# Conditioning products moved between engines and places, and the core's normalisation rewritten, in a two-part transformer kernel

**Profiler page.** The page is one execution under the profiler, slowest core; times in us unless marked ns, Lnnn a source line. Parts: engine busy times, 40 slices in busy tenths (PEclk is TensorE's granted clock), DMA queues, the critical chain, the costliest instruction groups (busy, mean ns, idle before and its releaser), DMA issues. The chain is left out here.

```text
span 3347.4 us, 52941 instructions
## 1 busy us (share of the span) xinstructions
PE 2985.4 (89%) x23036; PEld 2344.1 (70%) x23036; DVE 1618.0 (48%) x2973; ACT 1068.8 (32%) x1711; POOL 320.8 (10%) x466
## 2 busy tenths in 40 slices
PE   6888887888899878879999789999899999898998
PEld 5766766433698743347787667787678877677998
DVE  5455555322444642246666447666533325335554
ACT  4334443211344421133222223222322224134443
POOL 0122221212000011200001000001000000000000
PEclk9889888899999889989999999999999999998999
DMA  6333333699766259954444114456222223203452
GB/s 255 110 139 111 114 127 135 238 413 415 283 241 227 98 224 415 415 212 164 176 157 169 46 63 176 170 183 221 95 87 101 91 73 126 76 13 126 176 181 97
DMA packets 113911, 580.73 MB, mean 173 GB/s; under 512 B 24080, under 2 KB 26640, under 8 KB 60688
## 3 DMA queue, kind: packets, MB, share of 16 engines
q1 hardware_dynamic: 66160, 449.96, 35.0%
q0 software_dynamic: 47520, 127.39, 11.0%
HBM read 670.58 MB, written 1.05 MB: 201 GB/s over the span
## 5 line engine op out<-in xcount | busy, mean ns | idle before, releaser
L356 PE MATMUL ps<-t,t 128*128 128x512 f32 (+1 forms) x3488 | 1222.4, 350 | 121.4 <-DVE t L561 53.3
L357 PE MATMUL ps<-t,t 128*128 128x512 f32 (+1 forms) x3488 | 1215.2, 348 | 0.0
L358 PE MATMUL ps<-t,t 128*128 128x512 f32 (+1 forms) x3488 | 1213.6, 348 | 0.0
L356 PEld LDWEIGHTS ps<-t,t 128*128 128x128 f32 x3488 | 671.1, 192 | 224.7 <-issue 59.3
L333 DVE TENSOR_TENSOR t<-t,t 128x1024 fp32r<-128x1024 f32 x448 | 547.2, 1232 | 526.5 <-ACT t L314 526.4
L358 PEld LDWEIGHTS ps<-t,t 128*128 128x128 f32 x3488 | 670.9, 192 | 86.4
L357 PEld LDWEIGHTS ps<-t,t 128*128 128x128 f32 x3488 | 672.0, 193 | 84.4
L314 ACT ACTIVATE t<-t 128x1024 fp32r<-128x1024 f32 x448 | 470.1, 1055 | 574.3 <-PE ps L358 565.4
L1497 PE MATMUL ps<-t,t 128*32 128x512 f32 x1504 | 226.3, 626 | 44.3 <-DMA t<-in_experts_dram,t 35.6
L1497 PEld LDWEIGHTS ps<-t,t 128*32 128x32 f32 x1504 | 57.9, 114 | 188.4 <-issue 111.9
L429 POOL TENSOR_TENSOR t<-t,t 128x256 f32<-128x256 f32 (+1 forms) x48 | 50.0, 1042 | 1189.6 <-ACT t L414 1189.5
(11 more groups left out here) (318 smaller groups left out, 2988.1 us busy)
## 6 DMA issues: line engine op xcount, KB each, us to landing
t<-in_wall_dram SPq DMA_DIRECT2D x221, 1024.0 KB
t<-in_experts_dram SPq DMA_DIRECT2D x192, 1024.0 KB
t<-in_wmod_dram POOLq DMA_DIRECT2D x112, 512.0 KB, 5.6
t<-in_wdot_dram POOLq DMA_DIRECT2D x112, 512.0 KB, 3.6
t<-in_wmod_dram SPq DMA_DIRECT2D x16, 512.0 KB, 14.0
t<-in_wall_dram SPq DMA_DIRECT2D x10, 512.0 KB
t<-in_lora_dram POOLq DMA_DIRECT2D x8, 512.0 KB, 3.7
t<-in_rcst_dram POOLq DMA_DIRECT2D x1, 1536.0 KB, 6.4
```

The source lines that it names most:

```text
L356: e.matmul(out, lh, rh, start=start, stop=False, **kw)
L357: e.matmul(out, lh, rl, start=False, stop=False, **kw)
L358: return e.matmul(out, ll, rh, start=False, stop=stop, **kw)
```

**Old kernel.**

| what | before |
|---|---|
| median of the runs | 3338.42 us |
| the profiled execution's own time, its span | 3349.2 us, 3347.4 us |
| busy over the span: TensorE, VectorE, ScalarE, Pool | 89%, 48%, 32%, 10% |
| core, about 138 to 560 us: busy in 170 to 560 us (390 us): TensorE, VectorE, ScalarE, Pool | 323.19, 218.27, 165.87, 84.86 us |
| attention's input, about 880 to 1104 us: busy in 880 to 1115 us (235 us): TensorE, VectorE, ScalarE, Pool | 228.35, 106.50, 95.77, 13.07 us |
| one dot on VectorE in the feed-forward stages | 1.22 us |
| centring of a half on VectorE (sum, mean, subtraction) | 0.41, 0.17, 0.43 us |

**Computes.**

```python
mod = silu(c) @ ada_w[i] + ada_b[i]              # two layers, 6 x 1024 each
mod2 = silu(c_2) @ w_mod_2[i] + b_mod_2[i]       # two layers, 9 x 1024 each, also for c_ctx_2
# RWKV-7, both directions z, after the recurrence gave y (256 tokens x 16 heads x 64):
mean = mean(y, -1); var = mean(square(y - mean), -1)
y = (y - mean) * rsqrt(var + 64e-5) * ln_w + ln_b
bonus = sum(r * k_dir * r_k, -1) * v
o = sum(g * (y + bonus), over z)
# the second mixer's input
qkv = h @ w_qkv                                  # 1024 x 9216
```

**Patch.** Four parts.

- The job on TensorE is cut to 24 halves (12 blocks). Blocks 12 to 14 become 48 dots on VectorE, one beside each query or key product of attention's input; block 15 joins the dots of the feed-forward stages, at higher rates (16 dots more). The expert stages lose their pair of steps, and their last two weight buffers open with the stage.
- In the core, the 20 halves of the job keep their number, but stand elsewhere: 6 steps at p = 0, 28 in the waits for the gram products and behind the second power, 6 in the last back part.
- The core turns the values by a matrix of twice the width, [I, I - 1/64], and takes the centred ones into the recurrence; the sum, mean and subtraction on VectorE go.
- The variance's root goes from ScalarE's Sqrt and VectorE's reciprocal to an addition and a power of -0.5 on Pool.

```diff
 class Mods:
-        self.halves = self.halves[:2 * Dots.FIRST]
+        self.halves = self.halves[:24]
 class Dots:
     def pool_step(self, e, w, s):
-        if self.last(s):
-            self.fetch(e, w, self.turns[s][0] + self.ROOMS)
+        if s >= self.lag and self.last(s - self.lag):
+            self.fetch(e, w, self.turns[s - self.lag][0] + len(self.rooms))
 class Net:
-        self.dots = Dots(self)
+        quarter = [self.mring[:, HW * x:HW * x + HW] for x in range(4)]
+        self.dots = [Dots(self, "attn", range(12, 15), quarter[0:2], [self.mtail, quarter[3]], quarter[2], 0),
+                     Dots(self, "ffn", range(15, 30), quarter[0:3], [self.mtail, quarter[3]], None, 1)]
 class Moe:
         for x in range(8, MORE):
-            net.more_room(x, net.mring[:, SW * (x - 8):SW * (x - 7)], len(net.slots) + x, key=("moe", layer, "mods room"))
+            net.more_room(x, net.mring[:, SW * (x - 8):SW * (x - 7)], len(net.slots) + x, stage=i)
...
-        net.bg_pe.go(e, w, 1, at=6)
-        net.sums.note(("moe", self.l, "mods room"))
...
-        net.bg_pe.go(e, w, 1, at=7)
...
-        net.bg_act.go(e, w, 2)
...
-        net.bg_dve.go(e, w, 2)
...
-        net.bg_pool.go(e, w, 2)
+        if self.l == 0:
+            for marks, key in self.mods_rooms:
+                w.wait_ge(*marks.of(key))
+            net.dots[0].pool_start(e, w)
 class RwkvCore:
     def pe_front(self, e, w, p, z, k):
-        elif k in (2, 4):
-            net.bg_pe.go(e, w, 1.25, at=4 * z)
+        elif p == 0 and (k in (1, 3) or (k == 4 and z == 0)):
+            net.bg_pe.go(e, w, at=4 * z + 2)
     def pe_inner(self, e, w, p, z, k):
...
+            if p == 0 and z == 0:
+                net.bg_pe.go(e, w, at=2)
...
+            if j == 1 and p < 7:
+                net.bg_pe.go(e, w, at=4 * (1 - z))
             if j == 1:
                 w.wait_ge(*net.vecs.of(("gram", p, z, 1)))
...
+            if j == 2 and p < 7:
+                net.bg_pe.go(e, w, at=4 * (1 - z))
     def pe_back(self, e, w, p, z, k):
+        if (p, z) == (7, 1) and k in (4, 6, 8, 10, 12, 14):
+            net.bg_pe.go(e, w, at=0)
...
-                    o = 128 * cc + 64 * x if x < 2 else 256 + 64 * cc
-                    src = BK[hp, x, t:t + 64] if x < 2 else net.v[hp, p, t:t + 64]
-                    m = e.matmul(ps[64 * q:64 * q + 64, bs[h], o:o + 64], src, net.c("I64")[hp, :], start=True, stop=True)
+                    if x < 2:
+                        o = 128 * cc + 64 * x
+                        m = e.matmul(ps[64 * q:64 * q + 64, bs[h], o:o + 64], BK[hp, x, t:t + 64], net.c("I64")[hp, :], start=True, stop=True)
+                    else:
+                        w.wait_ge(*net.vecs.of("ways to turn"))
+                        o = 256 + 128 * cc
+                        m = e.matmul(ps[64 * q:64 * q + 64, bs[h], o:o + 128], net.v[hp, p, t:t + 64], self.ways[hp, :], start=True, stop=True)
     def act_back(self, e, w, p, z, k):
...
         elif k == 14:
-            w.wait_ge(*net.vecs.of(("centred", p, z)))
-            e.activation(self.ysq[z], self.yc[z], ACT.Square).then_inc(*net.acts.up(("y square", p, z)))
-        elif k == 15:
-            w.wait_ge(*net.vecs.of(("var", p, z)))
-            e.activation(self.st[z][:, 12:16], self.st[z][:, 8:12], ACT.Sqrt, bias=net.c("num")[:, 2:3], scale=1.0 / 64).then_inc(
-                *net.acts.up(("root", p, z)))
+            w.wait_ge(*net.vecs.of(("y", p, z, 3)))
+            e.activation(self.ysq[z], self.Y[z], ACT.Square, scale=0.125).then_inc(*net.acts.up(("y square", p, z)))
     def dve_inner(self, e, w, p, z, k):
+        if (k == 1 and p == 0 and z == 0) or (k == 4 and p < 7):
+            net.bg_dve.go(e, w, 2)
     def dve_back(self, e, w, p, z, k):
-        elif k == 13:
-            w.wait_ge(*net.vecs.of(("y", p, z, 3)))
-            e.tensor_reduce(st[:, 0:4], Y, AX.X, ALU.add).then_inc(*net.vecs.up(("sum", p, z)))
-            w.wait_ge(*net.vecs.of(("sum", p, z)))
-            e.tensor_scalar(st[:, 4:8], st[:, 0:4], -1.0 / 64, None, ALU.mult).then_inc(*net.vecs.up(("mean", p, z)))
-            w.wait_ge(*net.vecs.of(("mean", p, z)))
-            e.tensor_tensor(yc, Y, st[:, 4:8].unsqueeze(2).to_broadcast([128, 4, 64]), ALU.add).then_inc(*net.vecs.up(("centred", p, z)))
...
         elif k == 15:
-            w.wait_ge(*net.acts.of(("root", p, z)))
-            e.reciprocal(st[:, 16:20], st[:, 12:16]).then_inc(*net.vecs.up(("root over", p, z)))
-            w.wait_ge(*net.vecs.of(("root over", p, z)))
-            w.wait_ge(*net.vecs.of(("centred", p, z)))
+            w.wait_ge(*net.pools.of(("root over", p, z)))
+            w.wait_ge(*net.vecs.of(("y", p, z, 3)))
     def pool_back(self, e, w, p, z, k):
+        elif k == 15:
+            w.wait_ge(*net.vecs.of(("var", p, z)))
+            e.tensor_scalar(self.st[z][:, 12:16], self.st[z][:, 8:12], 64e-5, None, ALU.add).then_inc(*net.pools.up(("var kept off zero", p, z)))
+            w.wait_ge(*net.pools.of(("var kept off zero", p, z)))
+            e.tensor_tensor(self.st[z][:, 16:20], self.st[z][:, 12:16], self.st[z][:, 20:24], ALU.pow).then_inc(
+                *net.pools.up(("root over", p, z)))
 class AttnIn:
     def dve(self, e, w):
         for g in range(3):
             for o in range(16):
-                net.bg_dve.go(e, w, 0.26)
                 if g or o:
                     ws.dve(e, w)
+                net.dots_dve[0].go(e, w)
 class Ffn:
-    UP, DOWN = 3.1, 2.25
+    UP, DOWN = 3.35, 2.45
```

More of the change, by code:

```diff
@@ L637, in act_columns @@
         w.wait_ge(*net.vecs.of("column room"))
-        for x, (y, v) in enumerate(((0, 0), (1, 0), (1, 1))):
-            m = e.activation(net.cz[:, y, :, v], net.vc("c", 8 * x, 8), ACT.Silu)
-        m.then_inc(*net.acts.up("silu"))
+        e.activation(net.cz[:, :, 0], net.vc("c", 0, 8), ACT.Silu).then_inc(*net.acts.up("silu"))
     def pe_step(self, e, w, s, at=None):
@@ L651, in pe_step @@
                 for q in range(4):
-                    m = e.matmul(net.ps[32 * q:32 * q + 32, b, 256 * f:256 * f + 256], net.cz[:, min(j, 2) // 2, 4 * kq + q, :],
+                    m = e.matmul(net.ps[32 * q:32 * q + 32, b, 256 * f:256 * f + 256], net.cz[:, 4 * kq + q, :],
                                  self.at(i)[:, 256 * q:256 * q + 256], start=(kq == 0), stop=(kq == 1))
@@ L706, with __init__, landed, key @@
 class Dots:
[L712 to L718, removed]
+    def __init__(self, net, name, blocks, rooms, spreads, products, lag):
+        self.net, self.name, self.rooms, self.spreads, self.products, self.lag = net, name, rooms, spreads, products, lag
+        every = [(j, cb) for j, (_, _, n) in enumerate(Mods.JOBS) for cb in range(n)]
+        self.chunks = [(b, every[b][0], 8 * every[b][1] + o) for b in blocks for o in range(8)]
+        wanted = lambda j, o: 1 if j == 3 and o >= 40 else 2
+        self.turns = [(i, v) for i, (_, j, o) in enumerate(self.chunks) for v in range(wanted(j, o))]
         self.steps = len(self.turns)
     def room(self, i):
-        return self.net.mring[:, HW * (i % self.ROOMS):HW * (i % self.ROOMS) + HW]
-    def spread(self, v):
-        return self.net.mring[:, 3 * HW:4 * HW] if v == 0 else self.net.mtail
+        return self.rooms[i % len(self.rooms)]
+    def landed(self, i):
+        return self.net.s_dots[self.name, i % len(self.rooms)], 16 * (i // len(self.rooms) + 1)
+    def key(self, *what):
+        return ("dots", self.name) + what
     def last(self, s):
@@ L731, in act_spread @@
         net = self.net
-        for v in range(2):
-            w.wait_ge(net.s_spread, 32)
-            e.activation(self.spread(v), self.spread(v), ACT.Silu).then_inc(*net.acts.up(("spread conditioning", v)))
+        for v, spread in enumerate(self.spreads):
+            w.wait_ge(net.s_spread[self.name], 16 * len(self.spreads))
+            e.activation(spread, spread, ACT.Silu).then_inc(*net.acts.up(self.key("spread", v)))
     def dve_step(self, e, w, s):
@@ L739, in dve_step @@
         outs = net.mods.outs[j]
-        w.wait_ge(net.s_dots[i % self.ROOMS], 16 * (i // self.ROOMS + 1))
-        w.wait_ge(*net.acts.of(("spread conditioning", v)))
+        w.wait_ge(*self.landed(i))
+        w.wait_ge(*net.acts.of(self.key("spread", v)))
         if s:
-            w.wait_ge(*net.vecs.of(("dot", s - 1)))
-        e.scalar_tensor_tensor(out=net.products, in0=self.room(i), scalar=1.0, in1=self.spread(v), op0=ALU.mult, op1=ALU.mult,
-                               accum_out=outs[v][:, o:o + 1]).then_inc(*net.vecs.up(("dot", s)))
+            w.wait_ge(*net.vecs.of(self.key("dot", s - 1)))
+        e.scalar_tensor_tensor(out=self.products, in0=self.room(i), scalar=1.0, in1=self.spreads[v], op0=ALU.mult, op1=ALU.mult,
+                               accum_out=outs[v][:, o:o + 1]).then_inc(*net.vecs.up(self.key("dot", s)))
         if self.last(s):
-            net.vecs.note(("dots used", i))
+            net.vecs.note(self.key("used", i))
             if o % 8 == 7:
```

(86 more changed lines are left out.)

14 lines of the change are left out of this document (4 added, 10 removed).

**Effect.** The kernel now needs 0.62% less time.

The changed kernel takes 3322.61 us (median of six runs, 3316.51 to 3325.81); the kernel before takes 3340.86 us beside it. The ratio is 0.9938, 95% interval 0.9924 to 0.9951: 0.62% faster, some 18 to 21 us, where 42 were forecast. The profiled execution took 3324.26 us, its span is 3322.6 us; that is 24.8 us under the profiled execution of before, which was one of the slower ones (3349.2 us).

A forecast was written before the change was run, and what follows sets the result against it. The prediction took the core as a chain of waits with no engine full, and TensorE as busy throughout attention's input. Core 26, attention's input 11 and expert stages 5 us less: 3338 less 42, about 3296 us, between 3260 and 3325.

The forecast's parts named there:

- The root: Time-mixing core: without the root's ScalarE table loads and VectorE's wait, 1.0 us a half less, 16 us.
- The job's places: Core: six conditioning pairs go to fill and drain, fourteen to the gram wait; 0.8 us a half less, 13 us.
- The costs against it: Core: wider turning products and rows waiting for their transfers in fill and drain add 7 us together.
- Centring: Core: three VectorE operations go, 1.0 us a half, a quarter of it on the chain; 4 us less.
- Attention's input: Six pairs with transposes leave TensorE, 15 us; VectorE takes 48 dots, some chunks late; 11 us less.
- The expert stages: The two expert stages lose one pair each and get two buffers sooner; 5 us less.
- The feed-forward dots: Feed-forward halves: 16 more dots, claimed to be hidden behind TensorE.

**Why the sum was twice too large.**

The kernel got 0.62% faster (0.9938, interval 0.9924 to 0.9951), about 20 us, where 42 us were forecast: 26 in the time-mixing core and 16 outside it. The time lies in the range that was stated, 3260 to 3325 us, but only at its end. By the runs the core gave 12 us (5 to 19) and the rest 8 us (3 to 14). The main cause of what was gained is the root's move off ScalarE: with Sqrt and reciprocal put back alone, the kernel took 3338.44 us, 0.9993 of the time before, so that the move is worth 18 us (11 to 25). Next comes the conditioning product's move from TensorE to VectorE in attention's input. The main cause of what is missing is the conditioning job's new places in the core: forecast at 13 us, less most of 7 us of costs, they gave nothing that the runs can tell, mainly because TensorE's granted clock, which the sum took as given, was 0.88 in the core with the new order. Products that nobody reads, put where TensorE waited, kept the clock up and took the changed kernel to 3303.87 us.

In what follows p is one of the core's eight head pairs, a half one direction of a p, and a pair one step of conditioning rows with its step of transposes; the core's body is its seven middle p (14 halves), with the fill ahead of it and the drain behind it.

- **The root, 16 us forecast (1.0 us on each of 16 halves): right within what the runs know.** 27 table loads of 1.28 us left the window, and VectorE's wait for the root fell from 42.9 to 23.1 us. The power on Pool took 1.04 us and the addition ahead of it 0.23. A side cost was not foreseen: VectorE's four scalings behind the root take 0.87 us where Pool does nothing beside them, as in every half before the change. After it, twelve of the sixteen groups stand beside Pool's issue of four transfers and take 1.25 us, and two stand beside Pool's operations on the bonus and take 1.7 us; over the core 14.0 us became 20.5. The Trainium skill says in SBUF — State Buffer, section "Who interferes with whom", that VectorE and Pool share a pair of ports, and that an operation of VectorE with two inputs in SBUF contends with an operation of Pool that reads SBUF. The two groups at 1.7 us agree.
- **The job's places, 13 us forecast (0.8 us a half from TensorE's wait for VectorE's result on the gram products, and a third pair less in the body): this step failed.** The gram wait did go, from 17.7 to 2.3 us. But with the old places put back alone the kernel took 3321.6 us (0.9932), no more than the changed kernel. The runs know that difference to some 10 us and do not by themselves exclude the 6 us that the forecast left after its costs. In the traces the body was 5.9 us shorter in the new places, the fill 1.9 us and the drain 6.7 us longer. Two things took the gain.
  - *TensorE's clock.* The sum took it as given. In the changed order TensorE stands 1.8 us once in each p until VectorE has added the values carried over by the state. Behind all seven such waits of the body, and behind two waits of 1.0 us for ScalarE, stretches of 7 to 17 us at half clock began: the granted clock of the body was 0.88, against 0.93 with the old places. Six products a half that nobody reads, put into that wait, kept the clock at 0.99, the body took 304.6 us in place of 328.8, and the kernel 3303.87 us, 19 us less. The wait alone does not settle it: in the run with two pairs moved out of the drain, one p with the same waits kept the full clock. At the full clock the forecast for the body would have stood, by an estimate from single p: one takes 43.3 us in the new places, 44.5 with the old ones and two pairs, 45.8 to 46.2 with three, and seven p make 4 x 46.0 + 3 x 44.5 - 7 x 43.3 = 14 us. In that the body holds four pairs fewer, which stand in fill and drain. The Trainium skill, in TensorE: Matmul & The Clock Gate, section "What's actually happening", names two states of this clock, full rate when busy and half rate when idle. The trace agrees on the two levels, 1.00 and 0.50; it also shows half rate while TensorE was busy again, for 3.00 of 3.00 us soon behind such a wait.
  - *The drain.* It holds two pairs more. TensorE's busy time in it rose from 31.9 to 41.4 us, and the drain grew from 45.9 to 54.1 us; the waits for the pairs' transfers were 2.0 us of it, so that most of the growth looks like their work on the path; the two were not separated. With two of the three pairs moved into the last p's gram waits it took 45.2 us, and the kernel 3310.95 us, 11 us less (0 to 22). Part of those 11 us may be luck: in that run's trace the six p ahead, with the same products, took 7.6 us less at a higher clock.
- **The costs against it, 7 us for wider turning products, fill and drain: a little small.** Fill and drain alone came to 8.6 us against the run with the old places; the wider products were not measured by themselves.
- **Centring, 4 us forecast:** neither shown nor refuted; it was not tried alone. With the old places a p with two pairs took 44.5 us at the full clock where the kernel before took 46.17, so that root and centring together took 0.8 us off a half there, 13 us over sixteen, where 20 were forecast. Which of the two fell short, and whether the slower scalings did it, stays open. With the new places the same p took 43.3 us, and the core's change at the full clock is worth about 27 us over the body (3 x 46.17 + 4 x 47.9 against 7 x 43.3, all from p at 1.00), near the forecast 29 for those 14 halves; the four pairs that left the body help in that.
- **Attention's input, 11 us less forecast: right.** TensorE stays busy in all 84 of 84 us of a stretch within it; VectorE rises from 37.99 to 59.46 us of them, with its part of the 48 dots. Over the whole stage TensorE stood 4.6 us idle, against 2.7 before. The stage's copies span 175.5 us in place of 188.5, and 177.1 us with the old core. By medians, everything outside the core is worth about 8 us, interval 3 to 14.
- **The expert stages, 5 us forecast: this step failed too, nothing came.** From the core's last output to attention's first copy, which holds the first, it is 330.0 us, 330.1 before; the stretch with the second took 431.3 us, 430.7 before. In 168 us of the first the DMA share is 1.02 at 413 to 415 GB/s in both traces, so transfers rather than TensorE may set its length; no run tested that. The feed-forward dots were held to be hidden; from the first feed-forward copy to the last it is 1794.3 us against 1792.1.

How much of the body's shortfall is the clock's can only be bounded. The old core lost time to it as well: one profile had its body at 350.6 us (0.91), another, with the same instructions, at 339.7 (0.96), and at 1.00 it would be about 330 by the estimate above. The changed core's body was 328.8 us (0.88), and about 303 at 1.00. So the clock took 10 to 20 us before and 25 after: 5 to 15 us of the change's worth. That the changed kernel with the unread products came near the forecast (0.9881, 40 us less) is therefore luck: it is compared with a kernel that lost 10 to 20 us to the clock itself.

**What to carry to other kernels.**

Where short products wait on each other across engines, TensorE's clock is a term of its own: compare stretches at equal granted clock before a change is judged, and expect that a shortened wait can move the idle time to where the clock falls. Work that fills idle time belongs where the engine does wait: two pairs more at the end of the core lengthened that stage here by 8 us, and in the waits of the last p one of them cost nothing that shows. A root with a table of its own, sixteen times amid others, was worth about 1 us each to move to an idle engine. Where such a move puts two engines side by side, look at what else they run there.

**What the runs showed of the hardware.**

- Products that nobody reads can make a kernel faster: 96 of them took it from 0.9938 to 0.9881 of the time before, by a granted clock of 0.99 in place of 0.88 in the core's body. In another order, where the same place held 4.9 us of waits in place of 12.6, they cost 10 us (1.0031).
- The granted clock fell to half behind waits of 1.0 and 1.8 us, nine times in 329 us of which TensorE was busy for 293. In another run one p with the same waits kept the full clock.
- Pool's power on 128x4 values takes 1.04 us, its addition on the same 0.23 us.
- Four operations of VectorE on 128x64 values took 0.87 us with Pool idle, 1.25 us beside Pool's issue of four transfers, and 1.7 us beside two of Pool's elementwise operations.
- The same instructions took 350.6 and 339.7 us in two executions, with 0.91 and 0.96 of the clock granted; the six p with 5894 products took 281.1 and 273.5 us, at 0.89 and 0.93.
